# Feed-forward activations turned by VectorE and ScalarE instead of TensorE

### What is the reference?

```python
D_FF = 5632
...
    h = _rmsnorm(x, ffn_norm[l])
    gate, up = jnp.split(h @ w_gate_up[l], 2, axis=-1)
    x = x + (jax.nn.silu(gate) * up) @ w_down[l]
```

### Which lines change?

TensorE no longer transposes `nat` in the feed-forward stage. At the end of a pass VectorE writes `nat` to `tmp` with every 32x32 block transposed in place of itself. In the next pass ScalarE copies the blocks from `tmp` to where they belong in `hid_t`: sixteen copies of 32 partitions x 256 elements, four behind each of the weight conversions of units 1 to 4. One conversion of ScalarE's for the down projection (`jit`) moves from unit 4 to unit 5. VectorE's wait for the earlier copy (`h_sb`) moves behind its products.

```diff
--- before.py
+++ after.py
@@ -188,6 +188,7 @@
         BRANCH_ORDER = (1, 2, 0)
         FIRST_PIECES = (0, 1, 5)
         hid_t = arena[:, 0:4 * NF * SEQ].rearrange("p (k s) -> p k s", k=4 * NF)
+        hid_blocks = tmp[:, :].rearrange("p (k j t s) -> p k j t s", k=4, j=4, t=NT)
         lamb = small[:, 3840:4096].rearrange("p (f d) -> p f d", f=4)
 
         def part(a, n):
@@ -662,12 +663,6 @@
                     whole(units(l, B_OUT + j), 0, opa, j % 2, {1: last_merged} if j == 0 else {1: next_x}, N, need_m)
 
 
-                def hidden_t(j):
-
-                    pe.wait_ge(dve_emptied, l * DVE_GROUPS + (j * 2 + (CREDIT + V_FF + 2)))
-                    pe.wait_ge(h_sb, l * NF + j + 1)
-                    rows_to_cols(4, nat).then_inc(h_t, 1)
-
                 def need_ff(m):
                     if m == 0:
                         pe.wait_ge(x_lo, l * (2 * NC) + (2 * NC - 1))
@@ -683,7 +678,7 @@
                     for e in range(2):
                         pe.wait_ge(dve_emptied, l * DVE_GROUPS + j * 2 + (CREDIT + V_FF + e - 1))
                         if e == 0:
-                            whole(n, 0, opb, 0, {1: lambda: hidden_t(j - 1)})
+                            whole(n, 0, opb, 0, {})
                         else:
                             whole(n, UB, opb, 1, {})
 
@@ -693,14 +688,12 @@
                     for c in range(NC):
                         if first and c < 2:
                             pe.wait_ge(dve_emptied, l * DVE_GROUPS + (CREDIT + V_DN + c - 1))
-                        if first and c == 2:
-                            pe.wait_ge(h_sb, l * NF + (NF + 1))
                         for u in range(2):
                             unit(n, m0 + 2 * c + u, opa, JIT + 4 * (kk % 2) + KU * u, c, first and u == 0, last and u == 1)
                             if 2 * c + u in after:
                                 after[2 * c + u]()
 
-                down(units(l, B_DN), 0, 0, l * NF + 1, True, False, {1: lambda: hidden_t(NF - 1)})
+                down(units(l, B_DN), 0, 0, l * NF + 1, True, False)
                 with pe.Fori(0, (NF - 3) // 2) as i:
                     n = pe.snap(units(l, B_DN + 1) + i * (2 * UB))
                     for e in range(2):
@@ -1037,10 +1030,18 @@
                         ins = act.activation(sg[:, t], bank(0, t), ACT.Sigmoid, scale=rx[:, 2 + t:3 + t])
                     ins.then_inc(sig_ready, 1)
 
-                def hidden_sb(value, j):
-                    act.wait_ge(h_t, value)
-                    copy(hid_t[:, ds(j * 4, 4)], acc[:, 4:6, :].rearrange("p b (k s) -> p (b k) s", s=SEQ))\
-                        .then_inc(h_sb, 1)
+                def hidden_sb(value, j, q):
+
+                    if q == 0:
+                        act.wait_ge(h_t, value)
+                    for i in range(4):
+                        dst = hid_t[32 * q:32 * q + 32, ds(j * 4, 4), :].rearrange("p k (t i s) -> p k t i s", t=NT, i=4)
+                        ins = copy(dst[:, :, :, i], hid_blocks[32 * i:32 * i + 32, :, q])
+                    if q == 3:
+                        ins.then_inc(h_sb, 1)
+
+                def hidden_of(value, j):
+                    return {1 + q: (lambda n, q=q: hidden_sb(value, j, q)) for q in range(4)}
 
                 n, nq = bases(l, B_FF)
 
@@ -1055,7 +1056,7 @@
                 through(n, nq, UB, {})
                 with act.Fori(1, NF - 1) as j:
                     n, nq = bases(l, B_FF, j, 2)
-                    through(n, nq, 0, {1: lambda n: hidden_sb(l * NF + j, j - 1),
+                    through(n, nq, 0, hidden_of(l * NF + j, j - 1) | {
                                        7: lambda n: sigmoids(n, UB - 1, l * DVE_GROUPS + j * 2 + (CREDIT + V_FF))})
                     through(n, nq, UB, {})
 
@@ -1066,12 +1067,12 @@
 
 
                 n, nq = bases(l, B_FF + 2 * (NF - 1))
-                through(n, nq, 0, {1: lambda n: hidden_sb(l * NF + NF - 1, NF - 2), 4: lambda n: jit(l * NF + 2, 0, 0),
+                through(n, nq, 0, hidden_of(l * NF + NF - 1, NF - 2) | {5: lambda n: jit(l * NF + 2, 0, 0),
                                    7: lambda n: sigmoids(n, UB - 1, l * DVE_GROUPS + (2 * (NF - 1) + CREDIT + V_FF))})
                 n, nq = bases(l, B_DN - 1)
                 through(n, nq, 0, {4: lambda n: jit(l * NF + 3, 1, 1)})
                 n, nq = bases(l, B_DN)
-                through(n, nq, 0, {1: lambda n: hidden_sb(l * NF + NF, NF - 1)})
+                through(n, nq, 0, hidden_of(l * NF + NF, NF - 1))
                 with act.Fori(0, (NF - 3) // 2) as i:
                     n, nq = bases(l, B_DN + 1, i, 2)
                     for e in range(2):
@@ -1611,13 +1612,16 @@
 
                 def up_part(j, n):
                     wait(unit_done, n + (RING + 2 * UB))
-                    wait(h_sb, l * NF + j + 1)
                     for t in range(NT):
                         ins = dve.scalar_tensor_tensor(nat[:, t], bank(1, t), rx[:, 2 + t:3 + t], gg[:, t],
                                                        ALU.mult, ALU.mult)
                         if t == 0:
                             step(ins, False)
                     ins.then_inc(dve_emptied, 1)
+                    wait(dve_emptied, l * DVE_GROUPS + j * 2 + (CREDIT + V_FF + 2))
+                    wait(h_sb, l * NF + j + 1)
+                    dve.transpose(tmp[:, :].rearrange("p (b t s) -> p t b s", b=N // 32, t=NT),
+                                  nat.rearrange("p t (b s) -> p t b s", s=32)).then_inc(h_t, 1)
 
                 def jit(value, kk, slot):
 
```

### What does the profiler show before the change?

One profiled execution on the slowest core, in us unless ns is written; L12 is line 12 of the kernel. 1 busy time (PEld: TensorE's weight loads), 2 busy tenths in 40 slices (PEclk: granted clock), 3 DMA queues, 4 the chain that ended last, 5 costly groups with the idle time before them and its releaser, 6 DMA issues.

```text
span 2950.7 us, 35136 instructions
## 1 busy us (share of the span) xinstructions
PE 2936.3 (100%) x13385; PEld 2424.7 (82%) x13385; DVE 1731.3 (59%) x2118; ACT 1374.2 (47%) x1629; POOL 1.5 (0%) x9
## 2 busy tenths in 40 slices
PE   8999999999999999999999999999999999999999
PEld 7888888888888888888888888888888888888887
DVE  6587755576645554544575877555765554555454
ACT  4455554554444444444444455455544444444443
POOL 0000000000000000000000000000000000000000
PEclk9999999999999999999999999999999999999999
DMA  7666655665666666655666666656656666666555
GB/s 231 185 190 186 194 178 174 215 238 187 187 190 191 186 191 188 189 193 192 193 194 178 191 187 191 181 179 220 228 185 192 189 189 187 190 190 187 193 194 169
DMA packets 291270, 567.32 MB, mean 192 GB/s; under 512 B 18968, under 2 KB 24928, under 8 KB 291168
## 3 DMA queue, kind: packets, MB, share of 16 engines
q1 hardware_dynamic: 283872, 540.54, 60.3%
q10 hardware_dynamic: 7296, 25.44, 2.5%
HBM read 551.23 MB, written 14.68 MB: 192 GB/s over the span
## 4 chain that ended last, share of the span: by engine, by line
PE 98%; DVE 1%; ACT 0%; issue 0%; DMA 0%; ACTq 0%; DVEq 0%; PEld 0%; PEldq 0%
PE acc L368 62%; PE acc L373 31%; PE acc L391 1%; PE acc L400 1%; PE acc L398 1%; PE acc L406 0%; PE acc L411 0%; PE acc L412 0%; DVE w_lo L1093 0%; ACT w_hi L718 0%; DVE nat L1093 0%; DVE small L1093 0%; DMA small<-in_c_kv_norm_dram 0%; DVE arena L1093 0%; DVE tmp L1093 0%
## 5 line engine op out<-in xcount | busy, mean ns | idle before, releaser
L1093 DVE TENSOR_TENSOR w_lo<-w_raw,w_hi 128x1024 fp32r<-128x1024 f32 x1024 | 1252.6, 1225 | 1164.3 <-ACT w_hi L718 1158.3
L718 ACT ACTIVATE w_hi<-w_raw 128x1024 fp32r<-128x1024 f32 x1024 | 1085.0, 1060 | 1527.0 <-PE acc L373 1495.9
L368 PE MATMUL acc<-w_hi,opa_hi 128*128 128x512 f32 (+1 forms) x2368 | 936.5, 395 | 2.0 <-DVE opa_lo L1164 2.0
L368 PE MATMUL acc<-w_hi,opa_lo 128*128 128x512 f32 (+1 forms) x2368 | 920.6, 389 | 0.0
L368 PE MATMUL acc<-w_hi,opb_hi 128*128 128x512 f32 x1728 | 675.2, 391 | 0.0
L368 PE MATMUL acc<-w_hi,opb_lo 128*128 128x512 f32 x1728 | 672.4, 389 | 0.0
L373 PE MATMUL acc<-w_lo,opa_hi 128*128 128x512 f32 (+1 forms) x2368 | 630.4, 388 | 0.0
L368 PEld LDWEIGHTS acc<-w_hi,opa_hi 128*128 128x128 f32 x2368 | 445.3, 188 | 99.5 <-issue 13.4
L373 PEld LDWEIGHTS acc<-w_lo,opa_hi 128*128 128x128 f32 x2368 | 444.0, 188 | 90.7 <-DVE w_lo L1093 0.2
L368 PEld LDWEIGHTS acc<-w_hi,opa_lo 128*128 128x128 f32 x2368 | 445.6, 188 | 86.0
L373 PE MATMUL acc<-w_lo,opb_hi 128*128 128x512 f32 x1728 | 461.9, 389 | 0.0
(11 more groups left out here) (144 smaller groups left out, 937.7 us busy)
## 6 DMA issues: line engine op xcount, KB each, us to landing
w_raw<-in_w_gate_up_dram SPq DMA_DIRECT2D x352, 512.0 KB, 3.6
w_raw<-in_w_in_dram SPq DMA_DIRECT2D x336, 512.0 KB, 3.7
w_raw<-in_w_down_dram SPq DMA_DIRECT2D x176, 512.0 KB, 3.7
w_raw<-in_w_branch_dram SPq DMA_DIRECT2D x64, 512.0 KB, 4.6
w_raw<-in_w_out_dram SPq DMA_DIRECT2D x64, 512.0 KB, 4.0
gate_store<-nat ACTq DMA_DIRECT2D x24, 512.0 KB, 4.0
arena<-gate_store ACTq DMA_DIRECT2D x24, 512.0 KB, 5.8
w_raw<-in_w_kv_b_dram SPq DMA_DIRECT2D x16, 512.0 KB, 3.9
```

The costliest lines, as they stand in the source:

```text
L368: pe.matmul(bank(pair, t, width), op[j][:, kt + k, t * P:(t + 1) * P], w_hi[:, s, k, 0:width], start=(first and k == 0 and j == 0), stop=F ...
L718: return act.activation(out, in_, ACT.Copy, scale=scale)
L1093: return dve.tensor_tensor(out, a, b, op)
```

### How fast was the old version?

| | before |
|---|---|
| time, median of 3 runs | 2953.01 us (2952.89 to 2954.39) |
| time of the profiled execution | 2952.52 us |
| its span | 2950.7 us |
| TensorE matmul busy | 2936.3 us (100%) |
| TensorE weight load busy | 2424.7 us (82%) |
| VectorE busy | 1731.3 us (59%) |
| ScalarE busy | 1374.2 us (47%) |
| mean HBM traffic | 192 GB/s |
| granted TensorE clock, whole span | 1.0 |
| chain that ended last | TensorE 98%, VectorE 1% |

### What was expected?

The prediction took TensorE's matmul chain to bound the kernel; removing 22 transpose groups of 0.87 us saves 19 us, with the added work fitting in ScalarE's and VectorE's idle time, giving 2933 us, range 2929 to 2938.

### Did it help?

| | before | after |
|---|---|---|
| time, median | 2952.95 us (4 runs, 2951.36 to 2954.39) | 2933.28 us (4 runs, 2932.95 to 2934.38) |
| span of the profiled execution | 2950.7 us | 2931.5 us |
| one feed-forward pass on TensorE | 44.42 us | 43.52 us |
| VectorE busy | 1731.3 us | 1756.9 us |
| ScalarE busy | 1374.2 us | 1497.1 us |

The account below looks back on a forecast made before the run.

Parts of the forecast that it names:

- 22 groups of 0.87 us: TensorE's feed-forward chain: one group of eight transposes leaves each of 11 passes in two layers, 22 x 0.87 = 19 us.
- The stretch of 44.70 us: Feed-forward pass of 16 units before the change: ScalarE sat idle 25.3 us until TensorE freed a slot, VectorE 23.7 us.
- the added work: Feed-forward passes: one VectorE block transpose and sixteen ScalarE copies of 32x256, less one ScalarE copy of about 1 us.
- VectorE's transpose, for which no row stood: VectorE, once per pass: other 128x1024 operations take 1.23 us, and even twice that fits in its idle time.
- VectorE's wait for the earlier copy, said to be harmless in its new place: VectorE, feed-forward: the wait moves to a place where that copy is long done.
- ScalarE's copies: Behind four weight conversions: 0.37 to 0.47 us each; four with a conversion 2.5 to 2.9 us against 2.72 per unit.
- up to one had been allowed: ScalarE, feed-forward: it slips by at most about a microsecond over the four units with copies.
- 5.9 us of such lead: Conversions run four units ahead, so TensorE has about 3 x 2.72 - 1.06 - 1.23 = 5.9 us before it waits.
- strongest rival: ScalarE's small copies take 1.06 us each, slip 10 us, lose 4 us per pass: about 3022 us; slower given 0.03.

Follow-up runs that it names:

- run 21: No run number: 21 counts waits. The run is the changed kernel with 64 copies of 32x64 per pass behind one conversion: 3028.17 us, ratio 1.0259.

### Why was the prediction right?

The prediction was 2933 us (2929 to 2938); the kernel took 2933.28 us. Its argument was that TensorE's matmuls alone set the end, that the transposes leave this chain with the time they held it, and that the work put on ScalarE and VectorE fits into time in which they wait.

**Main cause: TensorE no longer spends its own time on the transposes, and TensorE sets the end.** In each pass eight transposes held the chain of waits for 0.87 us, and without them the pass became 0.90 us shorter (44.42 to 43.52 us); 22 x 0.90 = 19.8 us against 19.7 measured. With the eight transposes put back on TensorE, read by nobody, the kernel took 2952.90 us, the time of before (ratio 0.9999); with sixteen it took 2971.91 us. With no turning on any engine it took 2933.35 us, as changed. So it is the transposes themselves, at 0.109 us each, and not the reading of their result or a wait for it.

**The sum.** The prediction took 22 groups of 0.87 us, 19 us, off 2953 us. The step was right in kind; it left out about 0.03 us per pass, most of it the slightly longer weight group behind the transposes (1.83 against 1.81 us). Worked out, its sum is 2953.0 - 19.1 = 2933.9 us; the 0.03 us per pass, 0.6 us in all, make up what rounding to 2933 took off, so the last half microsecond of the agreement is luck, and less than the spread of the runs. The stretch of 44.70 us that it read as one pass is a little more than a pass of 44.42 us, and the sum does not use it.

**Nothing comes back on the other engines.** The prediction put the added work into idle time. With all turning left out, and one plain copy by ScalarE in its place, the kernel took 2933.35 us: the block transpose on VectorE and the small copies on ScalarE cost nothing in the end time beyond the spread of the runs (2932.95 to 2934.38 us with them, 2933.23 to 2934.27 without). VectorE's transpose, for which no row stood, was bounded by the other 128x1024 operations at 1.23 us and twice that; it took 1.245 us. VectorE's wait for the earlier copy, said to be harmless in its new place, was: in the pass read the block transpose starts behind the products with no idle time. ScalarE's copies were put at 0.37 to 0.47 us and took 0.414; four with a conversion took 2.80 us against a unit's 2.72, so ScalarE slipped by 0.2 us where up to one had been allowed. The Trainium skill, "ScalarE: Activation LUTs", section "What ACT_TABLE_LOAD costs", gives 186 ns + 0.833 ns per element for an instruction with immediate scale and bias on a tile of 128 partitions. The estimate by it is 399 ns for 256 elements and 239 for 64; the trace is near it, with 414 and 241 ns measured on 32 partitions.

**Why the copies are free: a lead, not idle time alone.** Conversions run four units ahead of TensorE, so ScalarE can fall behind for a while before TensorE waits. The prediction gave it 5.9 us of such lead; the trace shows 7.06, since the prediction had counted VectorE's remainder as needed at a unit's start, while TensorE uses it only for the last four of twelve matmuls. The same ScalarE work in 64 smaller copies took 2933.69 us when it was spread behind four weight conversions (ScalarE then 4.6 us late), and 3028.17 us when all stood behind one (9.5 us late). The latter lost 2.47 us per pass to the wait, near the 9.5 less 7.06 that the lead gives.

**What the other side's price left out.** The prediction's strongest rival was that each small copy takes as long as a full one, 1.06 us; it took 0.414, so the rival's condition did not hold. It was priced at the slip less the lead, some 10 less 5.9 us, 4 us per pass and 3022 us. The run with all copies behind one conversion slipped by nearly as much, 9.5 us, and took 3028.17 us, near that price, but by luck: the wait was only 2.47 us, and a second term came on top. In the pass read TensorE then ran the next eight matmuls in 3.60 us in place of 1.81, at a granted clock of 0.55, so a wait of 2.47 us cost 4.26. All but the first of the 22 waits cost 1.8 to 1.9 us beyond their length; behind the first, of 2.46 us, the clock stayed at 1.00 and the cost was 0.30 us. The Trainium skill, "TensorE: Matmul & The Clock Gate", section "HAM oscillation — how this bites in real kernels", describes this pattern, matmuls at the low clock again after each wait, for longer waits on a DMA. The trace agrees for 21 of the 22 waits, though they are shorter; the first one shows that the clock need not fall.

**A rule that would leave the transposes on TensorE.** The Trainium skill, "VectorE: DVE Perf Modes", section "Rules for kernel authors", advises TensorE for a 128x128 transpose where PSUM may be the destination. Here the measurement decides otherwise: TensorE's 0.87 us per pass stood on the path that sets the end, and the 6.6 us of ScalarE copies and 1.245 us of VectorE that replace them did not.

### What carries over to other kernels?

Where the chain of waits runs through one engine alone, take work from it even if the others need several times as long for it: here 0.9 us on TensorE (and a copy of about 1 us on ScalarE) went for 7.9 us elsewhere, and the kernel gained the 0.9 in every pass. This holds while the others have that much time to wait in. Spread that work so that no engine falls behind by more than its lead in the ring, which can be read from the timeline as the distance from a buffer being ready to its use; a mean load with room in it is no protection against one long piece, as the same copies at 2933.69 and 3028.17 us show. And price a wait of TensorE at more than its length, since the matmuls behind it can run at the lower clock: here 2.47 us of waiting cost 4.3 us in most passes.

### What did the runs show of the hardware?

- A wait of TensorE of 2.47 us was followed by 3.60 us at a granted clock of 0.55, which cost 1.79 us more; one unit before and one after it the clock was 1.00. Of 22 such waits in the run 21 cost 1.8 to 1.9 us more in this way; after the first, of 2.46 us, the clock stayed at 1.00 and the eight matmuls took 2.11 us in place of 1.81.
- Small ScalarE copies overlap in the run with 64 of them per pass: 32x64 copies lasted 0.241 us each, yet sixteen took 2.79 us, 0.174 us apiece. Copies of 32x256 showed none of it in the changed kernel (0.414 us each, four in 1.68 us).
- Eight 128x128 transposes of 4-byte elements in a row held TensorE's chain for 0.87 us and sixteen for 1.75, 0.109 us each, and going to them and back cost some 0.03 us.
- VectorE's transpose of 32x32 blocks of 4-byte elements took 1.245 us for 128x1024, the same in all 22 executions and about that of an ordinary operation of the shape (1.224 us).
